# Second attentions: neighbourhood and banded units take turns, each branch with an output bank and low halves of its own

### Which function is being tuned?

```python
ya = diff_attention(qa, ka, va, lam, lam_init, subln_g, t5_table[:, :A_HEADS])      # branch a, all keys
yb = neighborhood_attention(qb, kb, vb, rpb)     # branch b: 8 heads; meta keys and 8 rows x 16 columns of the grid
yc = window_gqa(qc, kc, vc, sink, t5_table[:, A_HEADS:])   # branch c: 8 heads, |i-j| <= 128, meta keys, a sink
# each: p = softmax(q k^T * scale + bias) over the visible keys; y = p v
merged = (jax.nn.sigmoid(xn @ w_gate[0]) * (ya @ w_branch[0])
          + jax.nn.sigmoid(xn @ w_gate[1]) * (yb @ w_branch[1])
          + jax.nn.sigmoid(xn @ w_gate[2]) * (yc @ w_branch[2]))
return merged @ w_out
```

### What was edited?

The list of units alternates b and c: (b, p, i), (c, p, i) for every p and i. Branch b writes all of its output strips to bank 6 and branch c to bank 7, and the first values of a strip wait for the low half of the same kind's previous strip. The address of c's low halves (YL_C) moves to where branch a's values stood, ML is placed in two pieces around it, and the bias strips of c are fetched between the bias windows of b.

```diff
-    for p in range(4):
-        units += [("b", p, g) for g in range(4)]
-    return units + [("c", p, i) for p in range(4) for i in range(4)]
+    for p, i in itertools.product(range(4), range(4)):
+        units += [("b", p, i), ("c", p, i)]
+    return units
...
-        ML, at = place("ML", at, DT, SEQ, dtype=F32R)
-        YL_C, at = place("YL_C", at, 4, SEQ, dtype=F32R)
+        ML_FIRST, _ = place("ML_FIRST", at, 2, SEQ, dtype=F32R)
+        YL_C, at = place("YL_C", FREE + 22 * L, 4, SEQ, dtype=F32R)
+        ML_REST, at = place("ML_REST", at, DT - 2, SEQ, dtype=F32R)
...
+        def out_bank_of(kind):
+            return PS[:, 6 if kind == "b" else 7, :]
+
         def out_of(u):
             kind, h, i = u
-            return PS[:, 6 + place_of[u] % 2, 0:128] if kind == "a" else PS[:, 6 + h % 2, 128 * i:128 * i + 128]
+            return PS[:, 6 + place_of[u] % 2, 0:128] if kind == "a" else out_bank_of(kind)[:, 128 * i:128 * i + 128]
...
-            if kind == "b" and h < 2:
-                return ("a_y", 15 + h)
-            return ("yl", count["yl", (4 if kind == "b" else 8) + h - 2])
+            if h == 0:
+                return ("a_y", 15 if kind == "b" else 16)
+            return ("yl", count["yl", (4 if kind == "b" else 8) + h - 1])
...
             for b in range(3, 16):
                 sync_bias(e, q, b)
-            for h in range(2, 4):
-                sync_strip(e, q, "c", h)
+                if b in (6, 10):
+                    sync_strip(e, q, "c", 2 if b == 6 else 3)
...
-                               "w_used", (lambda k, j=j: ("yl", 4 * j + k + 1)) if m == 0 else None)
+                               "w_used", (lambda k, b=b: ("yl", count["yl", 4 * b + k] if b else 9 + k)) if m == 0 else None)
```

More of the change, by code:

```diff
@@ L451, in build @@
         MH, at = place("MH", at, DT, SEQ, dtype=F32R)
-        ML, at = place("ML", at, DT, SEQ, dtype=F32R)
-        YL_C, at = place("YL_C", at, 4, SEQ, dtype=F32R)
-        assert at <= AFTER_V
+        ML_FIRST, _ = place("ML_FIRST", at, 2, SEQ, dtype=F32R)
+        YL_C, at = place("YL_C", FREE + 22 * L, 4, SEQ, dtype=F32R)
+        ML_REST, at = place("ML_REST", at, DT - 2, SEQ, dtype=F32R)
+        ML = [ML_FIRST[:, m, :] if m < 2 else ML_REST[:, m - 2, :] for m in range(DT)]
+        assert at <= AFTER_V - 640
         P, at = place("P", AT_N, 6, L)
@@ L1921, in act_mixers @@
                         e.activation(YH[:, 4 + h, :].rearrange("p (r c) -> p c r", r=8),
-                                     PS[:, 6 + h % 2, :].rearrange("p (c r) -> p c r", r=8), ACT.Copy).then_inc(S["yh"], 1)
+                                     out_bank_of(kind).rearrange("p (c r) -> p c r", r=8), ACT.Copy).then_inc(S["yh"], 1)
                     else:
-                        e.activation(YH[:, 8 + h, :], PS[:, 6 + h % 2, :], ACT.Copy).then_inc(S["yh"], 1)
+                        e.activation(YH[:, 8 + h, :], out_bank_of(kind), ACT.Copy).then_inc(S["yh"], 1)
         def dve_soft(e, q, u):
@@ L2012, in dve_mixers @@
                         e.tensor_tensor(YL[:, k, :].rearrange("p (r c) -> p c r", r=8),
-                                        PS[:, 6 + h % 2, :].rearrange("p (c r) -> p c r", r=8),
+                                        out_bank_of(kind).rearrange("p (c r) -> p c r", r=8),
                                         YH[:, k, :].bitcast(F32).rearrange("p (r c) -> p c r", r=8),
@@ L2016, in dve_mixers @@
                     else:
-                        e.tensor_tensor(YL_C[:, h, :], PS[:, 6 + h % 2, :], YH[:, k, :].bitcast(F32),
+                        e.tensor_tensor(YL_C[:, h, :], out_bank_of(kind), YH[:, k, :].bitcast(F32),
                                         ALU.subtract).then_inc(S["yl"], 1)
@@ L2142, in dve_gates @@
                 q.wait_ge("m_hi", m + 1)
-                e.tensor_tensor(ML[:, m, :], tt, MH[:, m, :].bitcast(F32), ALU.subtract).then_inc(S["m_lo"], 1)
+                e.tensor_tensor(ML[m], tt, MH[:, m, :].bitcast(F32), ALU.subtract).then_inc(S["m_lo"], 1)
         def sync_weights(e, q, first, end):
@@ L2241, in tensor_program @@
             pe_gates(e, q)
-            pe_out(e, q, "w_out_2", lambda k: (MH[:, k, :], ML[:, k, :]), lambda k: ("m_lo", k + 1))
+            pe_out(e, q, "w_out_2", lambda k: (MH[:, k, :], ML[k]), lambda k: ("m_lo", k + 1))
             pe_ffn(e, q, 3)
```

### What does the profiler show before the change?

The page is one execution under the profiler, slowest core; times in us unless marked ns, Lnnn a source line. Parts: engine busy times, 40 slices in busy tenths (PEclk is TensorE's granted clock), DMA queues, the critical chain, the costliest instruction groups (busy, mean ns, idle before and its releaser), DMA issues.

```text
span 2607.3 us, 44017 instructions
## 1 busy us (share of the span) xinstructions
PE 2506.5 (96%) x19440; PEld 2232.6 (86%) x19440; DVE 1194.2 (46%) x1771; ACT 827.0 (32%) x1321; POOL 148.9 (6%) x151
## 2 busy tenths in 40 slices
PE   7999999998788999999999999999989999999998
PEld 7999999985686888888999999899767888888886
DVE  4444333357645444433444433232876445444422
ACT  4222222235223323233322222212875223332221
POOL 1000000001421000011000000000000001000000
PEclk9999999998899999999999999999999999999999
DMA  4222232220001322233222232221211223222231
GB/s 152 91 88 98 83 94 93 81 76 4 3 4 45 99 93 95 88 96 95 88 95 85 93 89 94 84 83 62 81 43 61 95 95 101 97 95 91 94 97 61
DMA packets 71197, 212.69 MB, mean 82 GB/s; under 512 B 12668, under 2 KB 17852, under 8 KB 70880
## 3 DMA queue, kind: packets, MB, share of 16 engines
q1 hardware_dynamic: 69344, 209.03, 25.1%
q0 software_dynamic: 480, 0.73, 0.1%
q10 hardware_dynamic: 1184, 0.12, 0.0%
HBM read 207.61 MB, written 2.20 MB: 80 GB/s over the span
## 4 chain that ended last, share of the span: by engine, by line
PE 91%; DVE 4%; issue 3%; ACT 2%; DMA 0%; POOLq 0%; POOL 0%; DVEq 0%; ACTq 0%
PE PS L610 79%; PE PS L922 1%; PE PS L923 1%; PE PS L921 1%; PE PS L1346 1%; DVE P L1942 1%; PE PS L1307 1%; PE PS L1883 1%; PE PS L1358 1%; PE PS L1065 1%; PE PS L1326 0%; PE PS L1396 0%; PE PS L1859 0%; PE PS L1839 0%; PE PS L1051 0%
## 5 line engine op out<-in xcount | busy, mean ns | idle before, releaser
L610 PE MATMUL PS<-NHI,WH 128*128 128x264 f32 (+3 forms) x3072 | 802.5, 319 | 21.5 <-DMA CST<-in_consts 15.6
L610 PE MATMUL PS<-NLO,WH 128*128 128x264 f32 (+3 forms) x3072 | 799.6, 318 | 0.0
L610 PE MATMUL PS<-NHI,WL 128*128 128x264 f32 (+3 forms) x3072 | 797.0, 317 | 0.0
L672 DVE TENSOR_TENSOR WL<-WR,WH 128x1024 fp32r<-128x1024 f32 (+2 forms) x393 | 481.9, 1227 | 614.4 <-ACT WH L666 614.1
L666 ACT ACTIVATE WH<-WR 128x1024 fp32r<-128x1024 f32 (+2 forms) x393 | 397.2, 1011 | 780.4 <-PE PS L610 744.7
L610 PEld LDWEIGHTS PS<-NHI,WH 128*128 128x128 f32 x3072 | 507.3, 190 | 63.3 <-issue 18.0
L610 PEld LDWEIGHTS PS<-NLO,WH 128*128 128x128 f32 x3072 | 509.6, 189 | 40.3
L610 PEld LDWEIGHTS PS<-NHI,WL 128*128 128x128 f32 x3072 | 509.3, 190 | 39.3
L610 PE MATMUL PS<-HH,WL 128*128 128x264 f32 (+1 forms) x1056 | 281.8, 321 | 0.0
L610 PE MATMUL PS<-HH,WH 128*128 128x264 f32 (+1 forms) x1056 | 281.7, 321 | 0.0
L610 PE MATMUL PS<-HL,WH 128*128 128x264 f32 (+1 forms) x1056 | 281.4, 321 | 0.0
(11 more groups left out here) (336 smaller groups left out, 2328.4 us busy)
## 6 DMA issues: line engine op xcount, KB each, us to landing
WR<-in_ffn_gate SPq DMA_DIRECT2D x88, 512.0 KB, 3.5
WR<-in_ffn_up SPq DMA_DIRECT2D x88, 512.0 KB, 3.5
WR<-in_ffn_down SPq DMA_DIRECT2D x64, 512.0 KB, 3.5
WR<-in_ffn_down SPq DMA_DIRECT2D x32, 384.0 KB, 3.1
WR<-in_w_gate SPq DMA_DIRECT2D x24, 512.0 KB, 3.5
WR<-in_w_out SPq DMA_DIRECT2D x16, 512.0 KB, 3.5
WR<-in_in_rkv SPq DMA_DIRECT2D x12, 512.0 KB, 3.5
WR<-in_w_branch SPq DMA_DIRECT2D x24, 256.0 KB, 2.6
```

Source lines behind the costliest of these rows:

```text
L610: last = e.matmul(bank, left[:, cols], right[:, a:b] if right.shape[1] == L else right, start=(kt == 0 and left is wh and right is hi), st ...
L672: e.tensor_tensor(WL[:, i % NSPLIT, 0:w], WR[:, i % NR, 0:w], WH[:, i % NSPLIT, 0:w].bitcast(F32), ALU.subtract).then_inc(S["w_lo"], 1)
```

### How fast was the old version?

| what | value |
|---|---|
| median of 3 runs | 2606.51 us (2606.39 to 2611.81) |
| the profiled execution's own time | 2609.15 us |
| its span in the profile | 2607.3 us |
| TensorE busy over the span | 2506.5 us, 96% |
| VectorE / ScalarE busy over the span | 1194.2 us, 46% / 827.0 us, 32% |
| 1878 to 1918 us (branch b): TensorE / VectorE / ScalarE busy, clock | 35.05 / 27.00 / 30.27 of 40 us, 1.00 |
| 1918 to 1924 us (b gives way to c): the same | 5.70 / 4.46 / 3.90 of 6 us, 0.72 |
| 1924 to 1964 us (branch c): the same | 33.77 / 32.13 / 27.06 of 40 us, 0.96 |

### Did it help?

New time over old: 0.9972, so close to no change.

| what | before | after |
|---|---|---|
| median of 8 runs each | 2607.57 us (2605.07 to 2611.81) | 2601.41 us (2598.66 to 2604.58) |
| ratio after to before, 95% interval | | 0.9972 [0.9962, 0.9982] |
| span of the profiled execution | 2607.3 us | 2596.8 us |
| last copy of branch a to the first gate product | 1880.3 to 1973.0: 92.7 us | 1877.2 to 1964.2: 87.0 us |
| first gate product to the first high half of the merged output (MH) | 30.2 us | 28.7 us |

By the medians the kernel became 6.2 us faster; the ratio says 0.28%. The forecast was 1 us slower.

A forecast was written before the change was run, and what follows sets the result against it. TensorE, busy 85 to 88% in branches b and c, was taken as the limit in most rounds, losing time at strip ends. Mixing -2, bank waits +2 and the end +1 gave +1 us: 2607.5 us, range 2600.0 to 2615.0.

The forecast's parts named there:

- the price of the strip ends: Branches b and c: all eight strip ends remain, each with about 1.6 us of TensorE idle time ahead of the turns.
- the wait for an emptied bank: Values step waits for the same kind's previous low half, mostly where TensorE was idle anyway: 0.5 us per strip pair, 2 us.
- the end of the sequence: End of the b and c units: one more pair of halves near it, about 1 us added.
- nothing here removes a strip end: Strip ends of b and c: faster would need most of the 13.0 us back, but all eight ends remain.
- 13.0 us of idle time in front of the turns: TensorE's whole idle time ahead of the turns in b and c, about 1.6 us for each of eight strip ends.
- The danger that neighbouring ends add up: TensorE stands a further 2 us per strip pair and the clock falls behind each: about 2616 us; slower by over 0.2%: 0.29.
- mixing light and heavy rounds pays: Light b beside heavy c units: perhaps 0.3 us gained for two c units, 2 us in all.
- The clock: Within the slower case: the clock, already down to 0.72 between 1918 and 1924 us, falls behind each strip pair; about 2616 us.
- 49% for no change: Whole kernel: within 0.2% 0.49, faster by over 0.2% 0.22, slower by over 0.2% 0.29.

### Why was the prediction wrong?

Two causes can be told apart in the 6.2 us. The main one is that the strip ends of b and c hold up TensorE less: 1.6 us, with 1.0 us more from mixing light and heavy units, 2.6 us for the order itself. The other is the clock at the first gate products, 1.5 us. They make 4.1 us together. The rest of the 6.2 us is within what equal code shows.

The sum, by three traces of each kernel (MH is the merged output's high half):

| | before | after |
|---|---|---|
| last copy of branch a to first gate product | 92.7, 91.4, 91.3 | 87.0, 91.2, 89.4 |
| first gate product to first MH | 30.2, 30.2, 30.2 | 28.7, 28.7, 28.7 |
| both, mean | 122.0 us | 117.9 us |

The region around the change is 4.1 us shorter on average; the three timed ratios average 0.9981, about 5 us. At full clock throughout, the first part takes 87.0 us after (one trace shows it). Before, no trace shows it; its slices at a lower clock add up to at most 3.4, 1.7 and 1.7 us lost, so it would take 89.6 us (91.3 - 1.7) or more. That leaves 2.6 us or a little more for the order itself and 1.5 us for the gates' start; the falls of the clock among the units nearly cancel over three traces.

With the halves of b and c cut to 8 columns, the first part took 80.4 us in the old order and 79.4 us in the new one. So mixing gives 1.0 us, and the strip ends cost 89.6 - 80.4 = 9.2 us in the old order and 87.0 - 79.4 = 7.6 us in the new one.

Point by point:

- The step that failed is the price of the strip ends. The prediction kept their cost as it was, added 2 us for the wait for an emptied bank (0.5 us for each pair of strips) and 1 us for the end of the sequence, 3 us dearer in all. They became 1.6 us cheaper. About 0.5 us of it comes from the three pairs that repeat: two ends cost 2.5 us one by one and 2.1 to 2.4 us side by side. The remaining 1.1 us is left for the end of the sequence, where 1 us had been added.
- The sentence "nothing here removes a strip end" missed what matters about a strip end: whether TensorE still has turns to make behind it. Before, b's last strip ended in the middle (high half at 1926.9 us, last turn at 1968.0 us), and TensorE then stood for 2.0 us. After, it ends behind the last turn (high half at 1960.7 us, last turn at 1959.1 us). Ends with a turn behind them went from seven to six. That this one end accounts for the remaining 1.1 us is read from the traces; no run moved it alone.
- The prediction shared out the 13.0 us of idle time in front of the turns over eight strip ends, 1.6 us each. The trace has twelve such stops:

```profile
PE PS L1835 <- DVE P L2007: 13.0, 12, 2.0
```

- Seven of them, 10.2 us in all, stand behind strip ends of b and c, and five shorter ones, 2.8 us, do not. In a stop of the first kind VectorE stood for the high half (0.95 us in the chain), wrote the low half, and then still had a soft step and a join to do before TensorE could turn. The chain of waits of the kernel before at one such end, from the high half to the turn:

```profile
1913.27 0.95 ACT YH L1921
1914.31 0.90 issue
1915.20 0.23 DVE P L1960
...
1916.98 0.37 DVE P L2007
1917.39 0.28 PE PS L1835
...
1918.12 0.22 PE PS L1854 x2
```

- In the new kernel TensorE goes on as soon as the low half is there, with values and scores, while VectorE does the soft step and the join. The chain of the kernel after:

```profile
1902.11 0.49 ACT YH L1929
1902.62 0.70 DVE YL_C L2022
1903.37 0.49 PE PS L1859 x2
...
1905.47 0.23 DVE P L1965
```

- The new wait of the values for the low half was no addition of 2 us. It is there, 5.6 us of idle time, but it replaced idle time in front of the turns (13.0 to 2.9 us), and the longest single stop among the units fell from 2.0 to 1.4 us. The 4.5 us less of idle time overstate the gain, though: the two products behind such a wait take 0.49 us in the chain, where they take 0.22 us without it, six times over, 1.6 us. Whether the place of the wait matters by itself is not shown: the new order with spare output banks, and the old order with one bank for each branch, were not tried. The moved addresses and the other order of the bias fetches were not tried by themselves either, but in this stretch of both kernels neither TensorE nor VectorE waited for a transfer.
- The danger that neighbouring ends add up did not come true, nor do they share much. With the ends four rounds apart, b and c still alternating, the stretch took 88.4 instead of 87.0 us, but a pair of strips only 22.5 instead of 22.3 us; 1.0 of the 1.4 us lay behind the last scores, and VectorE stood 1.9 us for late bias windows.
- That mixing light and heavy rounds pays was right in kind, but its 2 us were twice the 1.0 us measured.
- TensorE stood 2.2 us ahead of the first gate product before and 2.5 us after, so that only 0.3 us of the 1 us for the end shows up there.
- The clock was used only as a danger, and in one direction. At the first gate products it fell in three traces of three of the old order, which cost 1.5 us, and in none of three of the new one. Whether the new order is the reason is not shown: alternating with the ends four rounds apart had the fall (30.2 us to the first MH), and with the halves cut to 8 columns it was the alternating order that had it (30.1 us, against 28.7 us in the old order). Among the units the falls struck both: two, one and one falls before, none, two and one after, and in the new order a pair of them cost 4.2 us. What decides whether a stop is followed by a fall stays open; longer stops did not mean more falls, as the 2.5 us stop ahead of the gates had none behind it and the 2.2 us stop had one.
- The Trainium skill, "TensorE: Matmul & The Clock Gate", Part 1, says of a kernel's slow first products that their number differs from run to run of the same kernel. The traces show the like in the middle of a kernel: three traces of the new kernel have none, two and one falls among the same instructions.
- The range of 2600 to 2615 us held the time; the centre and the chances (49% for no change) did not foresee that it would leave the noise on the fast side. A larger gain than the change's was at hand: moving the low half one round later in the old order, with no alternation at all, took the stretch to 80.3 us and the kernel to 0.9951 of its time, about twice what the change brought. Most of a strip end's cost in the old order was thus a wait that an order of steps could hide.

### What carries over to other kernels?

When an engine that works in order ends its round with a step that waits for another engine, find what stands behind that step and whether anybody waits for it: here writing a low half one round later gave 10 us, reordering 32 units about 5 us. A new wait is not an added cost where the engine would have stood anyway; follow one such place through all engines before giving it a price. Do the same for the beginning and the end of a reordered sequence, which can weigh more than the part that repeats: here 0.35 us for a pair of strips, 2.6 us or more over the whole. For differences below 0.3% of such a kernel, one comparison and one pair of traces mislead: cut the trace at landmarks around the change and compare the stretch, at like clock.

### What did the runs show of the hardware?

- The granted clock of TensorE fell from 1.00 to about 0.50 (from 2.4 to 1.2 GHz) among the units, at the end of a stop of 1.4 to 2.0 us or up to 2.3 us behind it. In the old order a fall touched two or three slices of 2 us, in the new one four (the slices above).
- Equal code differs by more than its medians suggest: on one chip the kernel before ran from 2600.3 to 2615.1 us in 12 runs, while its ratio to itself was 0.9996 [0.9984, 1.0007].
